# Prompt attention with paired row-tile scores, one masking-and-extremum instruction per sub-head, and a uniform expert loop

### Which function is being tuned?

```python
s = jnp.einsum('bqhd,bkhd->bhqk', q_blk, k) * scale          # 8 sub-heads of 64
s = jnp.where(k_pos[None, :] <= q_pos[:, None], s, -jnp.inf)
p = jax.nn.softmax(s, axis=-1).reshape(b, N_HEADS, 2, q, k)
a = p[:, :, 0] - lam * p[:, :, 1]
out = jnp.einsum('bhqk,bkhe->bqhe', a, v)
...
for e in range(N_EXPERTS):                                    # 32 experts, top 2 of one group per token
    hid = jax.nn.silu(t @ w_gate[e]) * (t @ w_up[e])
    out = out + combine[:, e:e + 1] * (hid @ w_down[e])
```

### What does the change do?

The scores of both sub-heads are now made as a pair, each with 64 channels on its own half of TensorE's rows, straight from qT and kT, and one semaphore event covers the pair; they wait for the maxima of the turn before and no longer for its exponentials. qT is stored negated. One VectorE instruction per sub-head adds the (negated) mask, writes the result to SBUF and reduces it to the row minimum. ScalarE takes the exponential in place there. Both such instructions of turn w + 1 now stand on VectorE's queue ahead of adiff of turn w. The padding copies are gone, a wide mask tile is new, and one router load waits for the last scores. The expert steps are the same for all but the first: the last one or two also gather and transpose rows that nobody uses, and fewer steps are written out.

```diff
 def expert_steps(eng, step, mid):
-    step(0, 0, 2)
-    step(1, 1, 2)
+    step(0, False)
     with eng.Fori(0, mid) as m:
-        step(m + 2, 2, 2)
-    step(mid + 2, 2, 1)
-    step(mid + 3, 2, 0)
+        step(m + 1, True)
...
-            sp.wait_ge(W["qz_done"], 8)
+            sp.wait_ge(W["s_ps"], 8 * HEADS)
...
-            def scores(w, u):
+            def scores(w):
                 i, h = divmod(w, HEADS)
-                if w == 0 and u == 0:
-                    pe.wait_ge(W["qz_done"], 1)
-                elif h == 0 and u == 0:
-                    pe.wait_ge(W["qz_done"], i + 1)
                 if w >= 1:
-                    pe.wait_ge(W["exp_done"], 2 * w + u - 1)
+                    pe.wait_ge(W["nmax_done"], 2 * w)
                 nk = P * (i + 1)
                 for a in range(0, nk, 512):
                     b = min(nk, a + 512)
-                    last = mm(psum[:, 2 * u + a // 512, 0:b - a], qz[i % 2][:, u, h, :], kT[:, h, a:b], start=True, stop=True)
+                    for u in range(2):
+                        r = slice(64 * u, 64 * u + 64)
+                        last = mm(psum[:, 2 * u + a // 512, 0:b - a], qT[r, h, P * i:P * i + P], kT[r, h, a:b], start=True, stop=True)
                 last.then_inc(S["s_ps"], 1)
...
-            scores(0, 0)
-            scores(0, 1)
+            pe.wait_ge(W["qT_sb"], NT)
+            scores(0)
             for w in range(8 * HEADS):
                 i, h = divmod(w, HEADS)
                 if w + 1 < 8 * HEADS:
-                    scores(w + 1, 0)
-                    scores(w + 1, 1)
+                    scores(w + 1)
...
-                if left:
-                    pe.wait_ge(W["xg_in"], 16 * j + 32)
-                    gather_transposes()
+                pe.wait_ge(W["xg_in"], 16 * j + 32)
+                gather_transposes()
                 if before:
-                    down_products(j - 1, before == 2)
+                    down_products(j - 1)
...
             def exps(w, u):
                 nk = P * (w // HEADS + 1)
                 act.wait_ge(W["nmax_done"], 2 * w + u + 1)
-                if w >= 2:
-                    act.wait_ge(W["adiff_done"], w - 1)
-                src = psum[:, 2 * u:2 * u + 2, :].rearrange("p b n -> p (b n)")[:, 0:nk]
                 k = 2 * (w % 2) + u
-                A(pe2[w % 2][:, u, 0:nk], src, ACT.Exp, bias=nm[:, k:k + 1], accum_out=ls[:, k:k + 1]).then_inc(S["exp_done"], 1)
+                s = pe2[w % 2][:, u, 0:nk]
+                A(s, s, ACT.Exp, scale=-1.0, bias=nm[:, k:k + 1], accum_out=ls[:, k:k + 1]).then_inc(S["exp_done"], 1)
...
             def maxima(w, u):
                 i = w // HEADS
-                dve.wait_ge(W["s_ps"], 2 * w + u + 1)
-                diag = scores[:, u, P * i:P * i + P]
-                TT(diag, diag, C("mask"), ALU.add).then_inc(S["mask_done"], 1)
-                dve.wait_ge(W["mask_done"], 2 * w + u + 1)
+                nk = P * (i + 1)
+                dve.wait_ge(W["s_ps"], w + 1)
+                if w >= 2:
+                    dve.wait_ge(W["adiff_done"], w - 1)
                 k = 2 * (w % 2) + u
-                RED(nm[:, k:k + 1], scores[:, u, 0:P * (i + 1)], AX_X, ALU.max, negate=True).then_inc(S["nmax_done"], 1)
+                nc.vector.tensor_tensor_reduce((pexp, pexp2)[w % 2][:, u, 0:nk], scores[:, u, 0:nk], maskw[:, SEQ - nk:SEQ], 1.0, -NEG,
+                                               ALU.add, ALU.min, nm[:, k:k + 1]).then_inc(S["nmax_done"], 1)
...
             for w in range(8 * HEADS):
                 i, h = divmod(w, HEADS)
                 if w + 1 < 8 * HEADS:
                     maxima(w + 1, 0)
+                    maxima(w + 1, 1)
                 dve.wait_ge(W["exp_done"], 2 * w + 2)
...
                 STT(adiff[:, 0:nk], p2[:, 1, 0:nk], ratio, p2[:, 0, 0:nk], ALU.mult, ALU.add).then_inc(S["adiff_done"], 1)
-                if w + 1 < 8 * HEADS:
-                    maxima(w + 1, 1)
...
-                if i + 2 < 8:
-                    if i >= 1:
-                        pool.wait_ge(W["rstdh_done"], i)
-                    pad_queries(i + 2)
+                if i >= 1:
+                    pool.wait_ge(W["rstdh_done"], i)
```

More of the change, by code:

```diff
@@ L207, in build @@
         adT = at("adT", O_H + 20 * K, [P, SEQ // P, P])
-        qz = [at(f"qz{i}", O_AB + 4 * K * i, [P, 2, HEADS, P]) for i in range(2)]
+        maskw = at("maskw", O_AB, [P, SEQ])
         ajunk = at("ajunk", O_H + 32 * K, [P, P])
@@ L310, in build @@
         wcvH_done wcvL_done state_in state_done cv_ps cg_done cu_done conv_done nc_out nc_done
-        qz_done s_ps mask_done nmax_done exp_done adiff_done adT_ps adT_sb o_ps ssqh_done rstdh_done att_done attT_ps attT_sb
+        wide_mask s_ps nmax_done exp_done adiff_done adT_ps adT_sb o_ps ssqh_done rstdh_done att_done attT_ps attT_sb
         dscore_ps kseq_in0 kseq_in1 kseq_in2 vseq_in0 vseq_in1 kp_ps kp_sb0 kp_sb1 qbd_done ds_ps dnew_done dmax_done dexp_done pair_done
@@ L514, in _ @@
                 load_down(e)
-            mid = sp.value_load(plan[0:1, MID:MID + 1], min_val=NE // LANES - 4, max_val=MAXS - 4)
+            mid = sp.value_load(plan[0:1, MID:MID + 1], min_val=NE // LANES - 1, max_val=MAXS - 1)
             for e in range(SLOTS, NE):
@@ L526, in _ @@
             load_down(NE - 1)
-            sp.wait_ge(W["y_out"], 16 * mid + 64)
+            sp.wait_ge(W["y_out"], 16 * mid + 16)
             sp.sem_inc(S["go_on"], 1)
@@ L897, in _ @@
             pe.wait_ge(W["plan_done"], 1)
-            mid = pe.value_load(plan[0:1, MID:MID + 1], min_val=NE // LANES - 4, max_val=MAXS - 4)
+            mid = pe.value_load(plan[0:1, MID:MID + 1], min_val=NE // LANES - 1, max_val=MAXS - 1)
             def gather_transposes():
@@ L903, in gather_transposes, with down_products @@
                 last.then_inc(S["xgT_ps"], 1)
-            def down_products(j, again):
+            def down_products(j):
                 code, turn = step_code(pe, j)
-                if again:
-                    pe.wait_ge(W["y_done"], j)
+                pe.wait_ge(W["y_done"], j + 1)
                 pe.wait_ge(W["hidT_sb"], j + 1)
@@ L922, in down_products, with expert_products @@
                 in_slots(pe, code, products)
-            def expert_products(j, before, left):
+            def expert_products(j, before):
                 code, turn = step_code(pe, j)
@@ L952, in _ @@
             expert_steps(pe, expert_products, mid)
-            down_products(mid + 3, True)
+            down_products(mid)
         def bc(ap, shape, axes):
@@ L1027, in copy_rows_T @@
                 nc.scalar.mul(to, psum[:, b, :].rearrange("p (h n) -> p h n", h=HEADS)[:, :, 0:n],
-                              SCALE if name == "q" else 1.0).then_inc(S[f"{name}T_sb"], 1)
+                              1.0 if name == "k" else -SCALE if t < NT - 1 else SCALE).then_inc(S[f"{name}T_sb"], 1)
             for t in range(NT - 2):
@@ L1191, in _, with expert_copies @@
             act.wait_ge(W["plan_done"], 1)
-            mid = act.value_load(plan[0:1, MID:MID + 1], min_val=NE // LANES - 4, max_val=MAXS - 4)
+            mid = act.value_load(plan[0:1, MID:MID + 1], min_val=NE // LANES - 1, max_val=MAXS - 1)
             def copy_xT():
                 nc.scalar.copy(xT[:, :, :], psum[:, 0:2, :].rearrange("p b (c n) -> p (b c) n", c=4)).then_inc(S["xT_sb"], 1)
-            def expert_copies(j, before, left):
+            def expert_copies(j, before):
                 act.wait_ge(W["gu_ps"], j + 1)
@@ L1201, in expert_copies @@
                 A(th[:, :], psum[:, 2, 0:FE], ACT.Tanh, scale=0.5).then_inc(S["th_done"], 1)
-                if left:
-                    act.wait_ge(W["xgT_ps"], j + 2)
-                    copy_xT()
+                act.wait_ge(W["xgT_ps"], j + 2)
+                copy_xT()
                 act.wait_ge(W["hidT_ps"], j + 1)
@@ L1402, in attention_rows @@
                 last.then_inc(S["att_done"], 1)
+            dve.wait_ge(W["wide_mask"], 1)
             maxima(0, 0)
@@ L1617, in _ @@
             STT(R["pv"], pcol[:, 1:2], float(NE - 1), pcol[:, 0:1], ALU.min, ALU.add).then_inc(S["tcols_done"], 1)
-            link(TS(R["mn"][0:1, 0:1], inc[0:1, NE - 1:NE], float(-3 * LANES - 1), None, ALU.add))
+            link(TS(R["mn"][0:1, 0:1], inc[0:1, NE - 1:NE], -1.0, None, ALU.add))
             link(nc.vector.tensor_copy(plan[0:1, MID + 1:MID + 2], R["mn"][0:1, 0:1]))
@@ L1658, in _, with expert_gates @@
             dve.wait_ge(W["rows_in"], 4 * ROWSEMS + 16 * NT + 16)
-            mid = dve.value_load(plan[0:1, MID:MID + 1], min_val=NE // LANES - 4, max_val=MAXS - 4)
-            def expert_gates(j, before, left):
+            mid = dve.value_load(plan[0:1, MID:MID + 1], min_val=NE // LANES - 1, max_val=MAXS - 1)
+            def expert_gates(j, before):
                 dve.wait_ge(W["th_done"], j + 1)
@@ L1679, in weighted_rows @@
```

(21 more changed lines are left out.)

### Where does the old version spend its time?

One profiled execution on the slowest core, in us unless ns is written; L12 is line 12 of the kernel. 1 busy time (PEld: TensorE's weight loads), 2 busy tenths in 40 slices (PEclk: granted clock), 3 DMA queues, 4 the chain that ended last, 5 costly groups with the idle time before them and its releaser, 6 DMA issues.

```text
span 1259.0 us, 16296 instructions
## 1 busy us (share of the span) xinstructions
PE 1086.9 (86%) x5645; PEld 682.9 (54%) x5646; DVE 512.1 (41%) x1043; ACT 287.5 (23%) x576; POOL 193.2 (15%) x327
## 2 busy tenths in 40 slices
PE   4789999999996799779897999887999997999920
PEld 0455778899994466555545888453333333333300
DVE  1643353233327877543333544471122221212147
ACT  1422121101104565532323222001111111111112
POOL 1212001100001212003330101001111111122124
PEclk9699999999998999978967999779999998999965
DMA  9998201111102113069855100645749999998146
GB/s 330 306 316 299 54 1 42 46 34 51 45 6 73 36 32 107 1 205 339 293 156 180 51 35 34 281 182 196 261 176 388 375 381 422 387 412 302 47 165 255
DMA packets 69700, 229.85 MB, mean 183 GB/s; under 512 B 12360, under 2 KB 25032, under 8 KB 54266
## 3 DMA queue, kind: packets, MB, share of 16 engines
q1 hardware_dynamic: 53130, 185.35, 39.4%
q0 software_dynamic: 16496, 43.49, 10.3%
HBM read 212.50 MB, written 27.32 MB: 190 GB/s over the span
## 4 chain that ended last, share of the span: by engine, by line
PE 68%; DMA 12%; DVE 8%; issue 6%; ACT 4%; SPq 2%; POOL 1%; POOLq 0%; ACTq 0%; DVEq 0%
PE psum L934 13%; PE psum L567 7%; PE psum L918 6%; DMA wada<-in_w_ada_dram 5%; PE psum L687 4%; PE psum L688 4%; PE psum L689 4%; PE psum L623 3%; PE psum L625 3%; PE psum L624 3%; PE psum L708 3%; DMA wgu<-in_w_up_dram 2%; PE psum L902 2%; PE psum L762 2%; PE psum L717 2%
## 5 line engine op out<-in xcount | busy, mean ns | idle before, releaser
L934 PE MATMUL psum<-wgu,xT 128*64 128x512 f32 x864 | 194.4, 603 | 16.8 <-issue 8.2
L934 PEld LDWEIGHTS psum<-wgu,xT 128*64 128x64 f32 x864 | 61.6, 139 | 129.6 <-issue 126.5
L918 PE MATMUL psum<-wdn,hidT 128*64 128x512 f32 x216 | 98.3, 598 | 6.0 <-issue 5.9
L919 PE MATMUL psum<-wdn,hidT 128*64 128x512 f32 x216 | 98.4, 598 | 0.0
L1665 DVE SCALAR_TENSOR_TENSOR gated<-th,psum 128x256 f32<-128x256 f32 x27 | 11.4, 421 | 208.4 <-ACT th L1201 208.4
L687 PE MATMUL psum<-hTH,wcvH 128*128 128x352 f32 x288 | 93.9, 326 | 2.1 <-DVE wcvL L1282 2.1
L688 PE MATMUL psum<-hTH,wcvL 128*128 128x352 f32 x288 | 93.0, 323 | 0.0
L689 PE MATMUL psum<-hTL,wcvH 128*128 128x352 f32 x288 | 93.0, 323 | 0.0
L623 PE MATMUL psum<-wH,hTH 128*128 128x512 f32 (+1 forms) x216 | 88.5, 410 | 2.4 <-DVE hTL L1271 2.4
L708 PE MATMUL psum<-kT,qz 128*128 128x512 f32 (+3 forms) x192 | 76.7, 512 | 15.2 <-ACT pexp L1071 13.4
L625 PE MATMUL psum<-wH,hTL 128*128 128x512 f32 (+1 forms) x216 | 86.1, 399 | 0.0
(11 more groups left out here) (297 smaller groups left out, 1848.1 us busy)
## 6 DMA issues: line engine op xcount, KB each, us to landing
wgu<-in_w_gate_dram SPq DMA_DIRECT2D x32, 1024.0 KB, 10.9
wgu<-in_w_up_dram SPq DMA_DIRECT2D x32, 1024.0 KB, 13.3
wdn<-in_w_down_dram SPq DMA_DIRECT2D x32, 1024.0 KB, 11.4
wada<-in_w_ada_dram SPq DMA_DIRECT2D x24, 1024.0 KB, 8.1
kseq<-in_cache_k_dram SPq DMA_DIRECT2D x64, 256.0 KB, 3.5
vseq<-in_cache_v_dram POOLq DMA_DIRECT2D x64, 256.0 KB, 3.6
yg<-y_scratch SPq DMA_DIRECT2D x16, 512.0 KB, 5.9
wcv<-in_w_in_dram SPq DMA_DIRECT2D x12, 512.0 KB, 3.8
```

The costliest lines, as they stand in the source:

```text
L918: mm(psum[0:LW, 5 + n, :], hidT[:, c, 0:LW], wdn[sa][:, c, a], start=(c == 0), stop=(c == FC - 1))
L919: last = mm(psum[LW:P, 5 + n, :], hidT[:, c, LW:P], wdn[sb][:, c, a], start=(c == 0), stop=(c == FC - 1))
L934: last = mm(psum[lo:lo + LW, 2, :].rearrange("p (g n) -> p g n", g=2), xT[:, c, lo:lo + LW], wgu[s][:, :, c, :], start=(c == 0), stop=(c = ...
```

### What were the times without the change?

| | before |
|---|---|
| median of three runs | 1269.44 us |
| the profiled execution's own time | 1260.67 us |
| its span in the trace | 1259.0 us |
| TensorE busy | 1086.9 us (86%) |
| VectorE busy | 512.1 us (41%) |
| ScalarE busy | 287.5 us (23%) |
| GpSimd busy | 193.2 us (15%) |
| first score to last exponential of the prompt | 379.6 to 525.9 us |

### What was predicted before the run?

The prediction took prompt attention to be bound by a ring across TensorE and VectorE. Longer ring +16 us, clock +3 and expert steps -1 to -2 gave +17 on 1269.4: 1286 us, range 1272 to 1308.

### What happened to the run time?

Slower: a run takes 0.87% more time than it did.

The changed kernel takes 1275.84 us (median of seven runs, 1268.65 to 1280.07) against 1262.6 us for the kernel before (seven runs, 1260.21 to 1269.63, the three known at the time of the prediction among them). The ratio is 1.0087, 95% interval 1.005 to 1.0124: slower by 0.9%, some 11 us (the two medians lie 13.2 us apart). The forecast of 1286 us stood 17 us (1.3%) above the 1269.4 us of then, which has turned out to be nearly the slowest of the seven; above their median of 1262.6 us it stands 23 us (1.9%). The direction was right, the time lay in the range, and the size was too large. The profiled execution took 1270.51 us, 9.8 us above that of before (1260.67).

The account below looks back on a forecast made before the run.

Parts of the forecast that it names:

- the ring: Prompt attention: adiff, transposes, next score, mask and maximum, reciprocals across TensorE and VectorE set the pace, 6.52 us at 1,024 keys.
- main term: Prompt attention: both fused instructions ahead of adiff lengthen the round by 1.0 us at 1,024 keys, +16 us in all.
- the way to end faster: Prompt attention: TensorE's queue really sets the pace, so saved score time partly comes through, about 1255 us; faster given 0.10.
- The row tiles overlap: Prompt attention scores: the two row tiles run together, so the pair takes 1.88 us, as one sub-head's score did.
- The 1320 us: Prompt attention scores: row tiles do not overlap, another 1.88 us at 1,024 keys, 34 us in all; no separate chance.
- The clock, +3 us: TensorE in prompt attention: with less matmul work per head the clock may stay low longer, +3 us.
- The expert steps, -1 to -2 us: Expert stage: one unrolled step fewer saves a 2.33 us issue gap, the last step gains 1.1 us of transposes.

### Why the direction was right and the size too large

The change made the kernel slower by 0.9% (ratio 1.0087, interval 1.005 to 1.0124; 1275.84 us against 1262.6). The main cause is shown: VectorE's second fused instruction of each turn, masking and reducing sub-head 1, now stands ahead of adiff, on the ring that sets the pace of prompt attention. With that one instruction put back behind adiff and everything else of the change kept, the kernel took 1251.62 us, 24 us less and 1.1% below the kernel before. What failed in the forecast is the size of its main term, +16 us for the longer ring, which measured 8.8 us at an equal clock; that term rested on the claim that the kernel before was bound by the same ring, which its chain of waits at 1,024 keys does not bear out.

- **The ring sets the pace: right for the changed kernel, wrong for the kernel before at many keys.** The prediction said that adiff, its transposes, the next scores, the maximum and the reciprocals form a ring between TensorE and VectorE that binds both kernels, and that fewer or freer scores would bring nothing. The chain of waits of the changed kernel at 1,024 keys holds exactly these pieces, 7.20 us a round. In the kernel before, the chain there runs through TensorE's queue and the exponential for which the next score waits, 6.63 us a round, and the transposes start 0.46 us after adiff has ended, because TensorE is still at the value products; over the whole stage they waited for adiff only 9 times, 6.8 us in all, against 30 times and 43.5 us in the changed kernel. The prediction had named this as the way to end faster, at about 1255 us; it came about once the second fused instruction was out of the ring, at 1251.62 us.
- **The row tiles overlap: right.** A pair of scores at 1,024 keys took 1.99 us at full clock; one sub-head alone had taken 1.88. The 1320 us that the prediction gave for tiles that do not overlap did not come. In the changed kernel TensorE's relief went into waiting for adiff. With the second fused instruction back behind adiff and the clock at 0.98 as before, the stage took 136.55 us, 7.1 less than before; so the rest of the change was worth something, which the longer ring hid.
- **The price of the longer ring, +16 us: the mis-sized term.** With the clock at 0.98 in both, the attention stage took 152.4 us against 143.6, so it was 8.8 us, not 16. Two steps of the estimate made it too large. The fused instruction was costed as long as adiff, 1.28 us, but the second starts 1.15 us after the first: from the first of these VectorE instructions to the reciprocals it is 2.30 us at 1,024 keys against 1.47 before, +0.83 and not +1.0, and 0.42 against 0.54 at 128 keys. Read so in one turn of each size and summed, that is about 11 us, an estimate. The other 2 us are the difference between the two kernels elsewhere in a round: at 1,024 keys the pair of scores is 0.11 us longer, and the scores start 2.37 us after adiff in place of 2.62, since the transposes no longer queue behind value products. Together that round grew from 6.52 to 7.20 us; the next one, which waited longer for TensorE's queue in the kernel before and took 6.85 us there, had less to lose. That the place of the one instruction measured 15.9 us, and the forecast said 16, is chance: the forecast counted both fused instructions in place of one mask and maximum, against the kernel before.
- **The clock, +3 us: right in kind, far too small.** TensorE stood idle more, and the granted clock of the stage fell from 0.98 to 0.81 in the profiled execution; in blocks of 128 and 256 keys it was 0.50. Matmuls that compute nothing used, put into the waits, brought it back to 0.98 and the stage from 166.3 to 152.4 us: 13.9 us was the clock in that execution. In another execution of the same attention code, with the old expert loop, the clock was 0.88 and the stage 158.3 us, so 5.9 us. This term varies from execution to execution. The clock gate of "TensorE: Matmul & The Clock Gate" in the Trainium skill, Part 1, which grants a lower clock to an array that is little used, is what these rows look like; by that rule the fillers should bring the clock back, and the trace agrees.
- **The expert steps, -1 to -2 us: too small in the traces, open in the times.** Between the first and the last gated product the changed kernel saved 8.9 us and lost 3.4 behind it, 5.5 in all. Part of it is the wait ahead of the loop's first matmul, 4.61 us before and 1.44 after, which the prediction had not counted, though a similar one of 2.33 us at the end was. With the attention part alone the kernel took 1278.81 us (ratio 1.0108, 1.0049 to 1.0167), 3.0 us more than with both parts, and the intervals overlap. With fillers in attention the same expert code took 335.1 and 336.0 us, as much as the old code's 335.4; so this gain hangs on something other than the steps themselves, which stays open.
- **Stages that the sum left out.** 3.7 us before attention and 3.8 us between it and the experts were shorter in the profiled pair. Nothing ties them to the change: in five kernels with nearly the same code there, the first varied by 6.4 us and the second by 8.0.
- **The time it was added to.** The 17 us were put on 1269.4 us, the median of three runs; the seven runs have 1262.6. So the forecast of 1286 stood 23 us above the kernel before, twice the measured 11.

So the profiled loss of 22.7 us in prompt attention is 8.8 us of longer work at an equal clock (15.9 for the place of one instruction, less 7.1 from the rest) and 13.9 us of clock, and 13.0 us came back elsewhere, 5.5 of it in the expert stage and behind it. The forecast of +17 was the sum of a ring term twice too large, a clock term too small and an expert term too small. For attention the two errors partly made up for each other: +19 us was forecast, and two executions gave 14.7 and 22.7. That is luck.

### What carries over to other kernels?

When two engines hand work to each other in a ring, add up the ring before and after a change and ignore the busy shares: here TensorE, VectorE and GpSimd all had less to do, and the kernel was slower. Whatever stands on an in-order queue ahead of the instruction that the ring waits for is in the ring, so an instruction of the next turn that fits beside the other engine's work belongs behind it. Check first that the ring is what held the kernel before: a queue that is nearly full, as TensorE's was here, can be the longer path. Thinning an engine's work can also cost it its clock, as it did TensorE here (0.98 to 0.81), and then the work that stays in the ring gets longer.

### What did the runs show of the hardware?

- Add, write to SBUF and minimum of 1,024 float32 columns from PSUM ran as one VectorE instruction of 1.22 us with a readout of 0.08 us; a second one started 1.15 us after the first. The separate reduction alone had taken 1.22 us, and the mask on 128 columns 0.30.
- The granted clock of one and the same attention code was 0.81 in one execution and 0.88 in another (with the old expert loop behind it), and with the waits filled 0.98. At 0.50 a block of 256 keys took 16.23 us; with the waits filled, at 1.00, the same block took 14.17 us.
- The first gate and up matmul of an expert step whose code is entered for the first time waited 1.3 to 4.6 us for nothing that the profile shows, and both kernels with matmuls added in the attention part had new such waits of 1.1 to 2.4 us in the expert steps, whose own code was the same; why stays open.
